# Hybrid decoder layer on 8 cores: each engine's steps sorted by modelled times, first rows fetched without a gate, causal mask added by TensorE

**Profiler page.** One profiled execution on the slowest core, in us unless ns is written; L12 is line 12 of the kernel. 1 busy time (PEld: TensorE's weight loads), 2 busy tenths in 40 slices (PEclk: granted clock), 3 DMA queues, 4 the chain that ended last, 5 costly groups with the idle time before them and its releaser, 6 DMA issues.

```text
span 1057.4 us, 15212 instructions; the slowest of 8 cores (1049.6 to 1057.4 us)
## 1 busy us (share of the span) xinstructions
PE 890.7 (84%) x4512; PEld 407.0 (38%) x4512; DVE 574.9 (54%) x886; ACT 465.7 (44%) x686; POOL 216.3 (20%) x289
## 2 busy tenths in 40 slices
PE   1146965868697878979999999999999999999998
PEld 1112422333243423424444444444444444444443
DVE  4144644455344433344453587788484677777432
ACT  2034335545565556758884344445220444444000
POOL 3002202311331126400010123333000132232000
PEclk9998989998789789969999999999999999999999
DMA  9994013332321012123365798677252433433142
GB/s 160 188 196 103 21 40 72 65 73 46 67 41 41 1 51 61 41 85 115 120 147 181 191 160 119 105 124 121 71 207 78 95 72 69 80 63 58 44 149 87
DMA packets 29311, 100.59 MB, mean 95 GB/s; under 512 B 3248, under 2 KB 4528, under 8 KB 28848
## 3 DMA queue, kind: packets, MB, share of 16 engines
q0 software_dynamic: 13968, 47.98, 28.2%
q1 hardware_dynamic: 15264, 51.64, 15.0%
HBM read 129.75 MB, written 16.78 MB: 139 GB/s over the span
## 4 chain that ended last, share of the span: by engine, by line
PE 58%; DMA 13%; ACT 9%; DVE 9%; issue 8%; POOL 2%; ACTq 1%; DVEq 0%; POOLq 0%; SPq 0%
PE ps L578 22%; PE ps L480 14%; PE ps L595 13%; DMA arena<-w_up 6%; DMA arena<-w_k 4%; PE ps L545 4%; PE ps L561 4%; ACT arena L682 2%; DVE arena L815 2%; DVE arena L778 2%; ACT arena L658 1%; DMA arena<-x 1%; ACT arena L619 1%; POOL arena L974 1%; ACT arena L711 1%
## 5 line engine op out<-in xcount | busy, mean ns | idle before, releaser
L480 PE MATMUL ps<-arena 128*128 128x512 bf16 x1056 | 285.6, 408 | 46.7 <-DVE arena L778 14.4
L578 PE MATMUL ps<-arena 128*128 128x512 bf16 x1408 | 307.2, 379 | 6.9 <-DMA arena<-w_up 6.9
L578 PEld LDWEIGHTS ps<-arena 128*128 128x128 bf16 x1408 | 136.8, 98 | 175.6 <-issue 13.8
L480 PEld LDWEIGHTS ps<-arena 128*128 128x128 bf16 x1056 | 104.7, 103 | 181.2 <-issue 88.6
L682 ACT ACTIVATE arena<-ps 128x1024 bf16<-128x1024 f32 (+2 forms) x160 | 140.5, 894 | 71.6 <-PE ps L545 68.0
L595 PE MATMUL ps<-arena 128*128 128x512 bf16 x704 | 153.6, 379 | 0.0
L902 DVE SCALAR_TENSOR_TENSOR arena<-ps,arena 128x1023 f32<-128x1023 f32 x88 | 112.6, 1279 | 73.5 <-ACT arena L711 37.6
L711 ACT ACTIVATE arena<-ps,arena 128x1024 f32<-128x1024 f32 x88 | 97.7, 1111 | 124.1 <-PE ps L578 62.5
L905 DVE SCALAR_TENSOR_TENSOR arena<-ps,arena 128x1022 f32<-128x1022 f32 x88 | 112.7, 1281 | 9.2
L595 PEld LDWEIGHTS ps<-arena 128*128 128x128 bf16 x704 | 68.5, 98 | 81.2
L545 PE MATMUL ps<-arena 128*128 128x512 bf16 (+1 forms) x320 | 90.2, 367 | 11.1 <-ACT arena L682 9.0
(11 more groups left out here) (83 smaller groups left out, 677.1 us busy)
## 6 DMA issues: line engine op xcount, KB each, us to landing
arena<-w_up POOLq DMA_DIRECT2D x44, 512.0 KB, 6.6
arena<-x SPq DMA_DIRECT2D x32, 512.0 KB, 5.0
arena<-w_ada POOLq DMA_DIRECT2D x24, 512.0 KB, 6.3
arena<-x1d SPq DMA_DIRECT2D x24, 512.0 KB, 4.7
x1d<-arena SPq DMA_DIRECT2D x16, 512.0 KB, 3.9
out<-arena SPq DMA_DIRECT2D x16, 512.0 KB, 2.7
arena<-w_down POOLq DMA_DIRECT2D x22, 256.0 KB, 10.5
arena<-w_out SPq DMA_DIRECT2D x8, 512.0 KB, 3.5
```

Source lines behind the costliest of these rows:

```text
L480: ins = pe.matmul(bank(BANK[u]), lhs, rhs, start=kc == 0, stop=kc == 7)
L578: ins = pe.matmul(P[:, t2 * 512:(t2 + 1) * 512], UPAN[idx % 3][:, kc, gv * 128:(gv + 1) * 128], H2T[kc][:, hf * 1024 + t2 * 512:hf * 1024 ...
```

**Starting point.**

- median of 3 runs: 1057.29 us
- profiled execution: 1058.9 us
- its span, slowest core (4): 1057.4 us, 15212 instructions
- spans of the cores: 1049.6 to 1057.4 us
- PE, DVE, ACT, POOL busy: 84%, 54%, 44%, 20% of the span
- first projection matmul: 69.7 us
- first u: 567 us

**Task.**

```python
h = rmsnorm(x, norm1_g) * (1 + sc1) + sh1               # x: (2048, 1024) per sequence
q, k, v, fg, xin, bg, cg = split(h @ w_in)              # 512 | 512 | 512 | 8 | 512 | 512 | 512 columns
q, k = rmsnorm per head (8 heads of 64)
fcum = cumsum(log_sigmoid(fg + b_forget))
for each block of queries:                              # forgetting attention
    logits = q.k / 8 + fcum[query] - fcum[key]
    logits = where(k_pos <= q_pos, logits, -inf)        # the causal mask
    attn = softmax(logits) @ v
conv  = bg * causal_dwconv3(cg * xin)
x     = x + g1 * (concat(attn, conv) @ w_out)
h2    = rmsnorm(x, norm2_g) * (1 + sc2) + sh2
u     = causal_dwconv3(h2 @ w_up)                       # 2 x 2816 columns
out   = x + g2 * ((silu(u_gate) * u_val) @ w_down)
```

**Change tried.** SEQ is made in two steps. tensor_order gives TensorE's order, much as before: merge now uses one function cost for every unit, na 4 comes after v 0, and a chunk's last fin after the first v of the next chunk (for chunk 3 after the first half output tile). Then build_sequence walks this order with a running time and puts each engine's part of a unit in the list as a unit of its own, at a modelled time after TensorE's end; the list is sorted by these times. So a norm is ns (ScalarE, SyncE's check) and xn (VectorE; SyncE's load), fg has fe, f1, f2 and f3, qk has qc and sq, fin has rl and km or qm, the convolution xs, cz, ct, bs and cm, and so on. VectorE's convolution steps get a second semaphore, v_z.

SyncE waits for a weight only ahead of tile 4 of x (for w_v). The second reading of x is split in two steps.

The mask is a 128x128 constant (0 or -1e30), and each diagonal block gets a second matmul, identity times this constant, that adds it to the scores before the exponential. affine_select, its semaphore and the waits on it are gone.

```diff
-MASKED = ordinals([("m", i) for i, it in enumerate(ITEMS) if it[2] == "m"])
+
+
+def cost(u):
+
+    if u[0] in ("s", "p"):
+        return sum(0.02 + n * 0.00042 for _, _, n, _ in ITEMS[u[1]][3]) + (0.2 if u[0] == "s" and ITEMS[u[1]][2] == "m" else 0.0)
+    return {"h": 0.86, "v": 0.86, "fg": 0.86, "qk": 0.86, "cx": 0.86, "cc": 0.86, "cb": 0.86, "oa": 0.86, "o": 0.86, "fin": 0.22,
+            "nb": 0.6, "mod": 0.6, "g1": 0.5, "g2": 0.5, "me": 0.6, "u": 3.43, "ya": 4.3, "yb": 0.43, "y": 4.72}.get(u[0], 0.0)
...
 def attention_units(tc):
 
     mine = [i for i, it in enumerate(ITEMS) if it[0] == tc]
-    out = [(("s", mine[0]), 0.45), (("s", mine[1]), 0.45)]
-    late = None
+    out = [("s", mine[0]), ("s", mine[1])]
     for n, i in enumerate(mine):
         if n + 2 < len(mine):
-            out.append((("s", mine[n + 2]), 0.45))
-        out.append((("p", i), 0.45))
-        if late is not None:
-            out.append((("e", late), 0.0))
-            late = None
-        if i in GROUP_END:
-            late = GROUP_OF[i]
-    out.append((("e", late), 0.0))
+            out.append(("s", mine[n + 2]))
+        out.append(("p", i))
     return out
 
 
...
 def projection_units(tc, extra):
 
     main = [group(("v", 4 * tc + t4)) for t4 in range(4)] + [group(("fg", tc))]
-    prev = None
-    for n in (4, 5, 6, 7):
-        main.append(group(("qk", tc, n)) + ([("fin", tc, prev)] if prev is not None else []))
-        prev = n
+    main += [group(("qk", tc, 4))]
+    main += [group(("qk", tc, n)) + [("fin", tc, n - 1)] for n in (5, 6, 7)]
     for j in range(4):
-        main.append(group(("cx", tc, j)) + ([("fin", tc, prev)] if prev is not None else [])
-                    + group(("cc", tc, j)) + group(("cb", tc, j)))
-        prev = None
-    for n in (0, 1, 2, 3):
-        main.append(group(("qk", tc, n)) + ([("fin", tc, prev)] if prev is not None else []))
-        prev = n
-    main.append([("fin", tc, prev)])
+        main.append(group(("cx", tc, j)) + ([("fin", tc, 7)] if j == 0 else []) + group(("cc", tc, j)) + group(("cb", tc, j)))
+    main += [group(("qk", tc, 0))]
+    main += [group(("qk", tc, n)) + [("fin", tc, n - 1)] for n in (1, 2, 3)]
+    if tc:
+        main[0] = main[0] + [("fin", tc - 1, 3)]
     out = []
     for n, us in enumerate(main):
-        out += [(u, 0.2 if u[0] == "fin" else 0.85) for u in us]
-        out += [(u, {"nb": 0.6, "mod": 1.0, "g1": 0.9}.get(u[0], 0.0)) for u in extra.get(n, [])]
+        out += us + extra.get(n, [])
...
+def tensor_order():
+
+    order = []
     for tc in range(4):
         extra = {}
+        if tc == 0:
+            extra[0] = [("na", 4)]
         if tc < 3:
             for k, n in enumerate((3, 7, 10, 14)):
                 t = 4 * (tc + 1) + k
-                extra[n] = [("nb", t), ("ev", t)] + ([("na", t + 1)] if t + 1 < NT else [])
+                extra[n] = [("nb", t)] + ([("na", t + 1)] if t + 1 < NT else [])
         if tc in (1, 2):
             for k, n in enumerate((0, 2, 4, 6, 8, 9, 11, 13)):
                 extra[n] = extra.get(n, []) + [("mod", 8 * (tc - 1) + k)]
...
 
     def out_tile(t):
-        return [(u, 0.85) for u in group(("oa", t)) + group(("o", t))]
-
-    outs += out_tile(0) + out_tile(1)
+        return group(("oa", t)) + group(("o", t))
+
+    outs += group(("oa", 0)) + [("fin", 3, 3)] + group(("o", 0)) + [("x5", 1)] + out_tile(1)
     for t in range(12):
         if t < 8:
-            outs.append((("na", 16 + t), 0.0))
+            outs.append(("na", 16 + t))
         if t + 2 < 12:
             outs += out_tile(t + 2)
...
+def build_sequence():
+
+    timed = []
+
+    def put(time, *units):
+        for u in units:
+            timed.append((time, len(timed), u))
+
+    for i in range(8):
+        put(9.0 + 4.1 * i, ("me", i), ("mm", i))
+    for t in range(4):
+        put((7.0, 9.0, 17.0, 21.0)[t], ("ns", t))
+        put((9.0, 11.0, 19.0, 23.0)[t], ("xn", t))
+        put((13.5, 17.5, 25.5, 29.5)[t], ("nb", t))
+        put(40.0 + t // 2, ("ea" if t % 2 else "ev", t))
+    now = 45.0
+    for u in tensor_order():
+        if u[0] == "na":
+            put(now, ("ns", u[1]))
+            put(now + 1.8, ("xn", u[1]))
+            continue
+        put(now, u)
+        now += cost(u)
+        key = u[1:]
+        if u[0] == "nb":
+            put(now + 0.1, ("ev",) + key)
+        elif u[0] == "v":
+            put(now + 0.1, ("vc",) + key)
+        elif u[0] == "fg":
+            put(now + 0.1, ("fe",) + key)
+            put(now + 1.8, ("f1",) + key)
+            put(now + 4.5, ("f2",) + key)
+            put(now + 7.0, ("f3",) + key)
+        elif u[0] == "qk":
+            put(now + 0.1, ("qc",) + key)
+            put(now + 0.9, ("sq",) + key)
+        elif u[0] == "fin":
+            put(now + 0.1, ("rl",) + key)
+            put(now + 1.5, ("km" if u[2] >= 4 else "qm",) + key)
+        elif u[0] == "cx":
+            put(now + 0.1, ("xs",) + key)
+        elif u[0] == "cc":
+            put(now + 0.1, ("cz",) + key)
+            put(now + 1.5, ("ct",) + key)
+        elif u[0] == "cb":
+            put(now + 0.1, ("bs",) + key)
+            put(now + 2.5, ("cm",) + key)
+        elif u[0] == "mod":
+            put(now + 0.1, ("md",) + key)
+        elif u[0] in ("g1", "g2"):
+            put(now + 0.1, ("gb", u[1] + (0 if u[0] == "g1" else 2)))
+        elif u[0] == "s":
+            put(now + 0.1, ("ex",) + key)
+        elif u[0] == "p" and u[1] in GROUP_END:
+            put(now + 0.2, ("el", GROUP_OF[u[1]]))
+            put(now + 1.6, ("em", GROUP_OF[u[1]]))
+        elif u[0] in ("oa", "o"):
+            put(now + 0.1, ("ra" if u[0] == "oa" else "rb",) + key)
+        elif u[0] == "u":
+            put(now + 0.1, ("sc",) + key)
+            put(now + 1.2, ("ed",) + key)
+            put(now + 1.3, ("st",) + key)
+            if u[1] % 2:
+                put(now + 0.6, ("si", u[1] // 2))
+                put(now + 3.95, ("gt", u[1] // 2))
+        elif u[0] in ("yb", "y"):
+            put(now + 0.1, ("ye",) + key)
+    return [u for _, _, u in sorted(timed)]
 
 
 SEQ = build_sequence()
 N = ordinals(SEQ)
 AT = {u: i for i, u in enumerate(SEQ)}
 
+LAST_SCORE = {}
+for _i, _it in enumerate(ITEMS):
+    LAST_SCORE[_it[0], _it[1] // 2] = _i
 for _tc in range(1, 4):
     for _n in range(4):
-        _last = max(i for i, it in enumerate(ITEMS) if it[0] == _tc - 1 and it[1] // 2 == _n)
-        assert AT["fin", _tc, _n] > AT["s", _last], (_tc, _n)
+        assert AT["qm", _tc, _n] > AT["s", LAST_SCORE[_tc - 1, _n]], (_tc, _n)
 
 
 def before(u, kind):
 
-    earlier = SEQ[:AT[u]]
-    if kind == "m":
-        return sum(1 for e in earlier if e[0] == "s" and ("m", e[1]) in MASKED)
-    if kind == "fk":
-        return sum(1 for e in earlier if e[0] == "fin" and e[2] >= 4)
-    return sum(1 for e in earlier if e[0] == kind)
+    return sum(1 for e in SEQ[:AT[u]] if e[0] == kind)
 
...
@@ -543,7 +592,10 @@
                     P = bank(BANK[u], 2)
                     for kb, q0, n, off in blocks:
                         ins = pe.matmul(P[:, off:off + n], KPAD[:, h, kb * 128:(kb + 1) * 128], QPAD[:, h, q0:512],
-                                        start=True, stop=True)
+                                        start=True, stop=kind == "f")
+                        if kind == "m":
+
+                            ins = pe.matmul(P[:, off:off + 128], IDENT, NEGM, start=False, stop=True)
                     ins.then_inc(s["pe_s"], 1)
                 elif u[0] == "p":
                     i = u[1]
@@ -553,8 +605,6 @@
                         pe.wait_ge(s["v_v"], 4 * (tc + 1))
                         freed(("A", g))
                     pe.wait_ge(s["a_p"], i + 1)
-                    if ("m", i) in MASKED:
-                        pe.wait_ge(s["p_mask"], MASKED["m", i])
                     A = bank(BANK["A", g])
                     c0 = 0 if h % 2 == 0 else 64
...
@@ -830,50 +884,56 @@
                         rows, z = halves(h)
                         dve.wait_ge(s["v_f"], 6 * (tc + 1))
                         dve.tensor_copy(out=QPAD[z:z + 32, h, :], in_=FT[z:z + 32, :]).then_inc(s["v_q"], 1)
-                elif u[0] == "cc":
+                elif u[0] == "cz":
                     _, tc, j = u
-                    k = 6 * (N[u] - 1)
+                    k = N[u]
                     zc = ZCAR[:, 2 * j:2 * j + 2]
-                    dve.wait_ge(s["a_xs"], N[u])
-                    dve.wait_ge(s["pe_cc"], N[u])
+                    dve.wait_ge(s["a_xs"], k)
+                    dve.wait_ge(s["pe_cc"], k)
+                    if k > 1:
+                        dve.wait_ge(s["v_z"], 3 * k - 3)
+                        dve.wait_ge(s["v_conv"], 3 * k - 3)
+                    dve.tensor_tensor(out=Z[:, 2:514], in0=bank(BANK["cc", tc, j]), in1=XS, op=ALU.mult).then_inc(s["v_z"], 1)
+                    dve.tensor_copy(out=Z[:, 0:2], in_=zc).then_inc(s["v_z"], 1)
```

(47 more changed lines are left out.)

216 lines of the change are left out of this document (100 added, 116 removed).

**Estimate beforehand.** Waits and half-clock time were taken to bound chunks 0 to 3, after a DMA-full start, and PE the rest. 1058.9 - 32 (start, chunk 0) - 57 (chunks 1 to 3) - 1 - 7 = 962, 960 on the median; range 925 to 1015.

**After the run.** New time over old: 0.930, so faster.

The changed kernel takes 984.1 us (median; the kernel before 1057.4 beside it). The ratio is 0.930, 95% interval 0.9285 to 0.9317: **73 us faster**, where 97 were forecast. The profiled execution took 982.1 us around a span of 980.6.

A forecast was written before the change was run, and what follows sets the result against it.

The forecast's parts named there:

- the forecast's own 940 to 985: Whole kernel: the band around the predicted 960 us, with the case of a bare mask included, given a chance of 0.55.
- The start: Before chunk 0: first projection matmul at about 50 us (46 to 52) instead of 69.7, 20 us of the gain.
- The rival by which the early tiles bring nothing: Start: DMA is full, x tiles 2 and 3 land as late as before, v 0 at about 64; 974 us, chance 0.10.
- Chunk 0, 61 us: Chunk 0 by its chains: v, fg and wait for tile 4 14, keys 12.2, convolutions 22, queries 12.5 us.
- Chunks 1 to 3, 57 us: Chunks 1 to 3: 57 us gained, some 60% of the 94 between the times before and the floors.
- the floors: Chunks 1 to 3: least times of 66, 77 and 85.5 us from PE's work or the chains, 94 us under before.
- The rival of two banks and VectorE's queue (1017): Chunks 1 to 3: PSUM banks 6 and 7 and DVE's queue bind, the 57 us are gone; 1017 us, chance 0.14.
- that of the floors (923): Chunks 1 to 3: queues were all that was wrong, so 94 us go instead of 57; 923 us, chance 0.15.
- Stage four, 1 us gained: Attention 3 with 12 output tiles: mask costs 2.4 us bare, about 3.5 of half-clock start goes; 1 us gained.
- The mask: Stages with attention: 128 matmuls spaced 0.054 to 0.076 us, taken at 0.076: 9.7 us in all, 2.4 per stage.
- The FFN, 7 us: Second half of FFN: PE's 6.4 us of waits for w_up and one 0.6 us wait go, PE bound for the rest.
- The slower rival (copies held by QC): Key and query copies: DVE waits for a free QC buffer, holding evictions; 3.4 us each gives 1070 us, chance 0.06.

**Why the prediction was right, and where it wasn't.**

984.1 lies in the range and, barely, in the forecast's own 940 to 985; the direction and the place of the gain were right, the size 24 us too large.

What carries the gain: the mask alone made the kernel 5 to 7 us slower, and the order with the early rows but without the mask reached 979 to 986 us on cores at the usual clock. So it is the order and the rows. Singly priced are the rows (7 us on the old order, 11 out of the new) and the place of the query multiply (about 10); the rest of the order, some 50 us, was measured only as a whole.

- **The start**: 46.0 for 50, at the early end of its 46 to 52. The rival by which the early tiles bring nothing is out: they came at 26 and 30. Most of these 4 us is no gain: tile 4 came when it was forecast, so TensorE waits 2.8 us longer for it.
- **Chunk 0, 61 us: the step that failed most.** v, fg and the wait took 18 instead of 14, since tile 4 cost 5.8 and not 3. Keys took 18.7 for 12.2: I halved a loop of before and did not ask what stands ahead of its first step in VectorE's queue. The scan did; with it behind the first copy the keys still took about 16, so the halving itself was too hopeful, and where those 4 us lie is open. Convolutions took 24 for 22, queries 10 for 12.5. The undoing of the early rows shows that some of this is the start's gain handed back.
- **Chunks 1 to 3, 57 us**: 54.5 measured. The 60% taken of the floors was a guess between bounds, and that it came out within 3 us is luck: no row carried it. The mechanism is borne out in part: the query multiply's place alone is about 10 of it, and the clock rose to 0.96, 0.98, 0.96, as forecast. But VectorE's waits at that multiply, forecast to be gone, fell from 21.0 to 8.3 us, and the copies were to be some 3 us apart; they are 3.3 to 6.5. The rival of two banks and VectorE's queue (1017) is out, and so is that of the floors (923).
- **Stage four, 1 us gained**: 4.9 lost. The mask's 2.4 are not borne out: alone, on the old order, it left this stage as it was, and the 2.3 us by which the stage is shorter with the select in the new order come with another merge. What was missed is merge: the text named cost as the new weight and priced nothing for it. The merge by fixed weights gave back 3.4 of the 4.9.
- **The mask**: spacing at the lower bound, nothing gained by GpSimd's free time, as counted. The hop from ScalarE to GpSimd to PE was put at nothing because PE waited for it 0.2 us; in the new order with the select these waits are at most 0.9 us a core, and the 5 us of that run have no cause yet.
- **The FFN, 7 us**: the wait for w_up went as said, but PE is not "bound for the rest": a product was sorted ahead of the edge add, 4 us. And xn was sorted behind an eviction that waits for a DMA, some 4 us in y (2.7 by the medians); the forecast had no term for that stage.

The slower rival (copies held by QC) was far off in its price, but its wait is there: at the key copies VectorE waits for GpSimd 4.2 us in chunk 0, 3.1 in chunk 2 and 10.1 in chunk 3, where it was 11.8 before. TensorE's waits for the copies of keys and queries in chunk 3 are 7.3 us, the largest left there.

**What to carry to other kernels.**

When a shared order is split into one queue per engine by modelled times, ask of each queue which step now stands ahead of a short one that PE needs: three of the losses mended here were such a pair (a scan ahead of a copy, a product ahead of an add, a DMA wait ahead of a scaling), and each cost 2 to 5 us and was mended by one placement. A merge that weighs by TensorE's time alone can make it wait for the engine that serves the short items: 3.4 us here. And time saved at the start is partly paid back by what was put off for it: here 7 to 9 of 20 us.

**What the runs showed of the hardware.**

- Behind a 128-column matmul the next starts 0.05 to 0.06 us later, though its own duration reads 0.22.
- 28 us of selects on GpSimd, beside a VectorE that is 43 to 65% busy in these stages, cost no measurable time.
- Two cores of a die ran at a granted clock of 0.79 over 140 us while the other two showed 0.98; a comparison by the slowest core then reads 11 us of it as the kernel's. What sets it off is open.
